# Reordering the tails of the second half and moving half of the next stage's first unit into them

## What was changed

- `TailNorm` replaces `Renorm` in `JoinTail`: the first half of each row of `M` is squared and weighed one column group earlier, so that only the second half is left after the last units; the rows of `X` are turned by a matrix product with a diagonal matrix of the inverse norms, in place of scaling and a transpose.
- In `gemm_seven` the first group is turned ahead of the last two products (2 and 3) of the last unit; after these follow a column tile of the next stage's first product for that group's tokens, the turn of the second group, and another column tile.
- The next stage does only the second group's half of these two tiles, plainly; for `swiglu_up` this takes the place of the first unit of seven block products.
- The final gain comes through the weight ring; `hT` and `mixedT` are allocated around the second expert stage and lent to it as two of its weight slots, in place of two slots of its own.

```diff
+class TailNorm(Renorm):
+    HALF = D // 2
...
+    def early_square(self, act, g):
+        for q, n, t in self.rows(g):
+            self.square(act, self.M(t)[:, :self.HALF], self.early_ss, n, self.sem["early_squared"])
+    def early_weigh(self, dve, g):
...
+            dve.tensor_tensor(self.M(t)[:, :self.HALF], self.M(t)[:, :self.HALF], self.gain[:, :self.HALF], ALU.mult) \
+                .then_inc(self.sem["early_gained"], 1)
...
+    def make_diagonal(self, dve, g):
+        dve.wait_ge(self.sem["inverse"], g + 1)
+        for q, n, t in self.rows(g):
+            dve.tensor_scalar(self.diagonal[:, n, :], self.core.ident[:], self.inv[:, n:n + 1], None, ALU.mult) \
+                .then_inc(self.sem["diagonal"], 1)
+    def turn(self, pe, g):
+        for q, n, t in self.rows(g):
+            pe.wait_ge(self.sem["diagonal"], n + 1)
+            for i in range(2):
+                for k in range(4):
+                    c = (4 * i + k) * P
+                    last = pe.matmul(self.bank(g, q, i)[:, k * P:(k + 1) * P], self.X(t)[:, c:c + P],
+                                     self.diagonal[:, n, :], start=True, stop=True)
+                last.then_inc(self.sem["turned"], 1)
...
 # norm_twice
-            sp.dma_start(gain, gain_source.partition_broadcast(P)).then_inc(gain_loaded, 16)
             core.ring.feed(sp, last_load)
...
-            dve.wait_ge(gain_loaded, 16)
+            core.ring.wait(dve, "final_gain")
...
 # gemm_seven, PE
                 for x in PRODUCT_ORDER:
+                    if renews and u == u0 + 1 and x == 2:
+                        steps.turn(pe, 0)
...
+            if renews:
+                tail.begin_next(pe, steps, 0)
+                steps.turn(pe, 1)
+                tail.begin_next(pe, steps, 1)
 # gemm_seven, ACT
+                if renews and u == u0 + 1:
+                    steps.pre_square(act, 0)
+                    steps.pre_root(act, 0)
                 act.wait_ge(product, after(u, 1))
...
+                if joins and 0 <= u - 1 - halves < pairs:
+                    rows_ready_early(act, u - 1)
+                    steps.early_square(act, u - 1 - halves)
+                if renews and g == 1:
+                    steps.move_on_scalar(act, 0)
...
+            if renews:
+                steps.pre_square(act, 1)
+                steps.pre_root(act, 1)
+                steps.move_on_scalar(act, 1)
 # gemm_seven, DVE
+                if renews and u == u0 + 1:
+                    steps.pre_inverse(dve, 0)
+                    steps.make_diagonal(dve, 0)
+                    steps.move_on_vector(dve, 0)
                 if u:
                     combine(u)
...
+                if joins and 0 <= u - 1 - halves < pairs:
+                    if u - 1 == halves:
+                        tail.wait_loaded(dve)
+                    steps.early_weigh(dve, u - 1 - halves)
...
+            if renews:
+                steps.pre_inverse(dve, 1)
+                steps.make_diagonal(dve, 1)
+                steps.move_on_vector(dve, 1)
...
+def token_half(core, pe, hT, w, c, g):
+    out = core.bank[c][:].rearrange("p (q g n) -> p q g n", q=2, n=P)[:, :, g, :]
+    for k in range(KT):
+        last = pe.matmul(out, w[:, k, c * P:(c + 1) * P],
+                         hT[:, k, :].rearrange("p (q g n) -> p q g n", q=2, n=P)[:, :, g, :],
+                         start=(k == 0), stop=(k == KT - 1))
+    return last
...
+    def begin_next(self, pe, steps, c):
+        if c == 0:
+            steps.wait_moved(pe, 0)
+            self.core.ring.wait(pe, self.following)
+        token_half(self.core, pe, self.hT, self.core.ring.view(self.following), c, 0)
...
 # swiglu_up, PE (its other engines start at unit 1, with a Silu of unit 0 from the banks)
+                if u == 0:
+                    for n in range(2):
+                        token_half(core, pe, hT, core.ring.view(name), n, 1).then_inc(plain, 1)
+                    continue
...
 # odd_mix, PE
+                if n < 2:
+                    token_half(core, pe, hT, w, c, 1).then_inc(projected, 1)
+                    return
...
 # plan, after the loads of the second layer's experts
+        if layer:
+            ring.plan("final_gain", dram["final_norm_g"].partition_broadcast(P), slot=ring.slots + EXPERT_SLOTS[layer] - 3)
...
 # program
-                      [kept[:, TX * D:TX * D + SLOT]], X)
-            second_part(core, X, M, out)
+            hT = core.sb(second_layer, "hT", KT, NX)
+            with ExitStack() as even:
+                catT = core.sb(even, "mixedT", KT, NX)
...
+                          [x[:].rearrange("p k n -> p (k n)") for x in (catT, hT)] + [kept[:, TX * D:TX * D + SLOT]], X)
```

More of the change, by code:

```diff
@@ L588, in move_on_vector, with __init__, square, post_square @@
             last.then_inc(self.sem["moved_on_vector"], 1)
+class TailNorm(Renorm):
+    HALF = D // 2
+    POST = ("early_squared", "early_mean", "early_gained") + Renorm.POST
+    PRE = ("squared", "mean", "rooted", "inverse", "diagonal", "turned", "moved_on_scalar", "moved_on_vector")
+    def __init__(self, core, own, sems, groups, X, ready, bank, junk, M, gain, hT=None, factor=None):
+        Renorm.__init__(self, core, own, (), groups, X, ready, bank, junk, hT=None, factor=factor, M=None, gain=gain)
+        self.sem = dict(zip(self.POST + (self.PRE if hT else ()), sems))
+        self.M, self.hT = M, hT
+        n = sum(len(g) for g in groups)
+        self.early_ss, self.post_ss, self.post_rms, self.post_inv = (core.sb(own, x, n) for x in (
+            "early_squares", "post_squares", "post_rms", "post_inverse"))
+        self.diagonal = core.sb(own, "inverse_diagonal", n, P) if hT else None
+    def early_square(self, act, g):
+        for q, n, t in self.rows(g):
+            self.square(act, self.M(t)[:, :self.HALF], self.early_ss, n, self.sem["early_squared"])
+    def early_weigh(self, dve, g):
+        c = self.numbers(g)
+        for q, n, t in self.rows(g):
+            dve.wait_ge(self.sem["early_squared"], n + 1)
+            dve.tensor_tensor(self.M(t)[:, :self.HALF], self.M(t)[:, :self.HALF], self.gain[:, :self.HALF], ALU.mult) \
+                .then_inc(self.sem["early_gained"], 1)
+        dve.tensor_scalar(self.early_ss[:, c], self.early_ss[:, c], 1.0 / D, EPS, ALU.mult, ALU.add) \
+            .then_inc(self.sem["early_mean"], 1)
+    def square(self, act, source, sums, n, sem):
+        if self.junked:
+            act.wait_ge(*self.junked)
+        act.activation(self.junk[:, :source.shape[-1]], source, ACT.Square, accum_out=sums[:, n:n + 1]).then_inc(sem, 1)
+        self.junked = (sem, n + 1)
+    def post_square(self, act, g):
+        for q, n, t in self.rows(g):
+            self.ready(act, g, q)
+            self.square(act, self.M(t)[:, self.HALF:], self.post_ss, n, self.sem["post_squared"])
+    def weigh(self, dve, rows):
+        for q, n, t in rows:
+            dve.wait_ge(self.sem["post_squared"], n + 1)
+            dve.tensor_tensor(self.M(t)[:, self.HALF:], self.M(t)[:, self.HALF:], self.gain[:, self.HALF:], ALU.mult) \
+                .then_inc(self.sem["gained"], 1)
+    def post_inverse(self, dve, g):
+        c = self.numbers(g)
+        self.weigh(dve, self.rows(g)[:-1])
+        dve.wait_ge(self.sem["post_squared"], c.stop)
+        dve.wait_ge(self.sem["early_mean"], g + 1)
+        dve.scalar_tensor_tensor(out=self.post_ss[:, c], in0=self.post_ss[:, c], scalar=1.0 / D, in1=self.early_ss[:, c],
+                                 op0=ALU.mult, op1=ALU.add).then_inc(self.sem["post_mean"], 1)
+        self.weigh(dve, self.rows(g)[-1:])
+        dve.wait_ge(self.sem["post_rooted"], g + 1)
+        dve.reciprocal(self.post_inv[:, c], self.post_rms[:, c]).then_inc(self.sem["post_inverse"], 1)
+    def join(self, dve, g):
+        dve.wait_ge(self.sem["early_gained"], self.first(g + 1))
+        Renorm.join(self, dve, g)
+    def make_diagonal(self, dve, g):
+        dve.wait_ge(self.sem["inverse"], g + 1)
+        for q, n, t in self.rows(g):
+            dve.tensor_scalar(self.diagonal[:, n, :], self.core.ident[:], self.inv[:, n:n + 1], None, ALU.mult) \
+                .then_inc(self.sem["diagonal"], 1)
+    def turn(self, pe, g):
+        for q, n, t in self.rows(g):
+            pe.wait_ge(self.sem["diagonal"], n + 1)
[5 more added lines that the diff above has]
+                last.then_inc(self.sem["turned"], 1)
+    def wait_moved(self, pe, g):
+        pe.wait_ge(self.sem["moved_on_scalar"], self.first(g + 1))
+        pe.wait_ge(self.sem["moved_on_vector"], self.first(g + 1))
@@ L655, with norm_twice @@
 SEQ0 = NC + 2
-def norm_twice(core, X, M, hT, factor, last_load, gain_source, gain, inv):
-    names = ("gain_loaded", "weighed", "squared", "squared_on_vector", "summed", "rooted", "inverted", "scaled_on_scalar",
+def norm_twice(core, X, M, hT, factor, last_load, gain, inv):
+    names = ("weighed", "squared", "squared_on_vector", "summed", "rooted", "inverted", "scaled_on_scalar",
```

(119 more changed lines are left out.)

## What the kernel has to compute

```python
def second_block(x, ...):
    for layer in range(DEPTH):
        h = rmsnorm(x, mix_pre_g[layer])
        m = even_mixer(h, ...) if layer % 2 == 0 else odd_mixer(h, ...)   # end with "@ w_out"
        x = x + rmsnorm(m, mix_post_g[layer])
        h = rmsnorm(x, ffn_pre_g[layer])
        x = x + rmsnorm(swiglu(h, ...), ffn_post_g[layer])               # ends with "@ w_down"
    return x
```

## The kernel as it stood

| what | value |
|---|---|
| time, median of 3 runs | 4309.14 us (4306.15 to 4310.95) |
| the profiled execution's own time | 4309.26 us |
| its span | 4307.5 us |
| mean granted TensorE clock | 0.955 |
| PE busy | 3828.9 us, 89% of the span |
| DVE busy | 2168.2 us, 50% |
| ACT busy | 895.8 us, 21% |

### Its profile

One profiled execution on the slowest core, in us unless ns is written; L12 is line 12 of the kernel. 1 busy time (PEld: TensorE's weight loads), 2 busy tenths in 40 slices (PEclk: granted clock), 3 DMA queues, 4 the chain that ended last, 5 costly groups with the idle time before them and its releaser, 6 DMA issues. The chain is left out here.

```text
span 4307.5 us, 68143 instructions
## 1 busy us (share of the span) xinstructions
PE 3828.9 (89%) x28492; PEld 2504.5 (58%) x28492; DVE 2168.2 (50%) x4280; ACT 895.8 (21%) x2182; POOL 426.5 (10%) x554
## 2 busy tenths in 40 slices
PE   5988988995999969899899598887989998989998
PEld 3577567772444435565677343333358877458877
DVE  2777577554222216576746433333365455564455
ACT  2244234411000021341621100001230001441000
POOL 0033014100111110340700000000000000000000
PEclk8999999997999989999899799998999999999999
DMA  5510420027999961211311699994112222121221
GB/s 214 191 37 12 167 98 17 21 79 272 386 387 388 386 237 59 75 45 45 133 59 60 264 395 397 399 405 153 57 64 73 74 88 93 39 103 59 88 88 54
DMA packets 244255, 674.39 MB, mean 157 GB/s; under 512 B 16601, under 2 KB 30566, under 8 KB 243950
## 3 DMA queue, kind: packets, MB, share of 16 engines
q1 hardware_dynamic: 233966, 653.26, 40.6%
q0 software_dynamic: 9984, 16.78, 1.8%
HBM read 652.85 MB, written 17.15 MB: 156 GB/s over the span
## 5 line engine op out<-in xcount | busy, mean ns | idle before, releaser
L3548 PE MATMUL bank<-weight_ring_extra_b,xs_b 128*32 128x512 f32 x3024 | 336.2, 594 | 18.7 <-DMA weight_ring_extra_b<-in_moe_w_up 18.7
L2675 PE MATMUL bank<-heads_out_b,swiglu_sums_b 128*128 128x256 f32 x1056 | 235.2, 379 | 4.3 <-DVE swiglu_sums_b L2722 4.3
L3548 PE MATMUL bank<-weight_ring,xs_b 128*32 128x512 f32 x1936 | 220.1, 605 | 16.7 <-DMA weight_ring<-in_moe_w_up 10.5
L3640 ACT ACTIVATE moe_silu_b<-bank 128x256 f32<-128x256 f32 x80 | 25.5, 383 | 967.0 <-PE bank L3548 967.0
L3548 PEld LDWEIGHTS bank<-weight_ring_extra_b,xs_b 128*32 128x32 f32 x3024 | 94.4, 110 | 224.8 <-issue 208.5
L2675 PEld LDWEIGHTS bank<-heads_out_b,swiglu_sums_b 128*128 128x128 f32 x1056 | 200.5, 190 | 32.3 <-issue 5.1
L3651 DVE TENSOR_SCALAR xs_b<-bank,factor_b,mod_b 128x64 f32<-128x64 f32 (+1 forms) x384 | 95.4, 324 | 228.1 <-PE bank L3532 228.1
L3605 PE MATMUL bank<-weight_ring_extra_b,moe_hidT_b 128*32 128x256 f32 x3104 | 175.6, 384 | 9.7 <-DMA weight_ring_extra_b<-in_moe_w_down 8.2
L3692 DVE TENSOR_TENSOR heads_out_b<-heads_out_b,bank 128x256 f32<-128x256 f32 x256 | 90.1, 414 | 173.0 <-PE bank L3585 172.9
L1661 POOL TENSOR_TENSOR d_level_b<-d_low_b,d_mask_b 128x256 f32<-128x256 f32 x144 | 116.4, 837 | 552.3 <-DVE d_far_b L1920 552.0
L2675 PE MATMUL bank<-hT_b,weight_ring 128*128 128x256 f32 x704 | 162.4, 384 | 3.2 <-PEq L192 3.2
(11 more groups left out here) (602 smaller groups left out, 7761.6 us busy)
## 6 DMA issues: line engine op xcount, KB each, us to landing
weight_ring_extra_b<-in_moe_w_down SPq DMA_DIRECT2D x38, 2048.0 KB
weight_ring_extra_b<-in_moe_w_gate SPq DMA_DIRECT2D x75, 1024.0 KB
weight_ring_extra_b<-in_moe_w_up SPq DMA_DIRECT2D x75, 1024.0 KB
weight_ring<-in_ada_w SPq DMA_DIRECT2D x24, 2048.0 KB
weight_ring<-in_moe_w_gate SPq DMA_DIRECT2D x48, 1024.0 KB
weight_ring<-in_moe_w_up SPq DMA_DIRECT2D x48, 1024.0 KB
weight_ring<-in_moe_w_down SPq DMA_DIRECT2D x21, 2048.0 KB
weight_ring<-in_ssd_w_in SPq DMA_DIRECT2D x12, 2048.0 KB
```

The costliest lines, as they stand in the source:

```text
L2675: last = pe.matmul(out, lhs[:, k, :], rhs[:, k, :], start=(k == 0), stop=(k == HK - 1))
L3548: last = pe.matmul(in_bank(g)[lanes[c], :], xs[:, e % 2, kt, g * GROUP:(g + 1) * GROUP], w[:, k, :, c * COLS:(c + 1) * COLS], start=(kt == 0),
L3640: last = act.activation(sl[:, g, :], in_bank(g)[:, 0:COLS], ACT.Silu)
```

## Timing with the edit

The edit hardly moved the run time (-0.35%).

| what | before | after |
|---|---|---|
| time, median (11 runs each) | 4309.14 us (4303.51 to 4333.62) | 4297.64 us (4285.84 to 4304.78) |
| ratio after to before | | 0.9965, 95% interval 0.9952 to 0.9979 |
| the profiled execution's own time | 4309.26 us | 4301.19 us |
| its span | 4307.5 us | 4299.5 us |
| start of the second half (its first square of X) | 2956.17 us | 2963.72 us |

A forecast was written before the change was run, and what follows sets the result against it. TensorE was taken as bound in the tails by waits through ACT and DVE; gains of 5, 2 and 5 us there, 3.7 at the opening and 1.4 last made 17, so 4292, plus one for added work: 4293 us, range 4286 to 4302.

The forecast's parts named there:

- added work: Whole kernel: one us allowed for work added to DVE and ACT, taking the forecast from 4292 to 4293 us.
- products ending near 3217.5 us: First tail: with the first group's turn inside the last unit, the products end near 3217.5 us, not 3212.50.
- Idle of 33.4 us ahead of the turns: Tails: TensorE waits on a chain through ACT and DVE, idling 33.4 us before the three pairs of turns.
- A turn of 32 instructions: First group's turn inside the last unit: 3.7 us at 0.12 us per instruction, after a stall of about 1.5 us.
- The second diagonal: First tail: comes about 9 us after the products end, not 14, near 3226.3, through half rows and no scaling.
- About 5 us of idle: First tail, ahead of the second turn: 5 us of idle lets the clock fall, so that turn takes about 5.5 us.
- First and third tail: First tail's unit ends near 3243, 5 us earlier; the third tail is alike, 5 us.
- Second tail: Gains 2 us, with a longer stall before the first turn and a following stage that saved no sums.
- The longer stall: Second tail: a longer stall before the first turn, one of two reasons for a gain of only 2 us.
- Opening: Opening of the second half: DVE no longer waits 3.7 us of its 4.89 for the gain.
- last tail: Last tail of the kernel: half rows give about 1.4 us.

## Looking back

### Why the prediction was right, and where it missed

The forecast was 4293 us by 17 us of gain, one of which it held back for added work; measured were 4297.64 us as a median, 11.5 us below the kernel before, and a ratio of 0.9965, about 15 us. In the traces the second half, the only part whose work changed, became 15.5 us shorter. That the profiled execution gained only 8.0 us need not be an effect of the change: it entered the second half 7.5 us late, while two other executions with the same lent weight slots entered it at 2956.1 and 2956.6 us, like the kernel before (2956.2). Part of the gap between 11.5 and 15.5 us may lie in that first part too; the runs do not settle it.

**The main cause.** The column tiles of the next stage's first product carry the gain. With the tiles alone taken out, and the half rows, diagonals and early turn kept, the kernel took 4309.62 us, 12 us more than with them and a ratio to before of 1.001 (0.9999 to 1.002). In its profiled execution, the slowest of ten, the second half was 21.1 us longer than with them. They pay twice: one tile fills idle time of PE while ACT and DVE finish the second group (idle 5.4 us, not 8.9, ahead of the second turn of the first tail), and the next stage is left with 32 instructions and no wait for sums in place of 56 with a wait of 3.7 us. The half rows may add to it: with the rows of the result squared and weighed whole again, the second half of one execution was 9.7 us longer, but the median only 1.7 us, within the scatter. The final norm's gain vector, loaded ahead of its stage, is worth 3.8 us: loaded in the stage again, it put the opening's first turn 10.35 us behind the first square, not 6.54.

**What works against it.** The first group's turn inside the last unit costs time. It stands ahead of the two last products, and the second group's whole chain waits for those. Put behind them, with its moves behind the second group's root, it brought the kernel to 4277.58 us, 20 us less than the changed kernel by the medians, and the second half was 16.5 us shorter by the traces. The prediction counted this cost into its sum (products ending near 3217.5 us in the first tail, not 3212.5), but did not see that it is larger than the net gain of the three tails in which the turn stands, 9.4 us by the traces.

Point by point, what was forecast ahead of the colon and what was measured behind it:

- Idle of 33.4 us ahead of the turns bounds the tails: right; it fell to 21.8 us.
- A turn of 32 instructions takes 3.7 us at full clock, with 1.5 us of stall before it: 3.84 and 0.83 us in the first tail (32 times the 0.12 us that it worked from is 3.84 too).
- The second diagonal about 9 us after the last products: the second turn started 9.05 us after the last products gave way to the first tile (3229.81 less 3220.76).
- About 5 us of idle let the clock fall again, so the second turn takes 5.5 us: idle 5.4, 5.9 and 5.2 us, turns 6.45, 5.55 and 5.64 us. The granted clock was 0.56, near its half level, in the stretch of the first tail's second turn, and 1.00 in the tile behind it. The Trainium skill, "TensorE: Matmul & The Clock Gate", section "What's actually happening", says that "the default state is throttled, and activity releases the throttle"; this stretch agrees.
- First and third tail 5 us each: 4.2 and 5.3. The first lost 0.9 us in the second turn (6.45 us, not 5.5).
- Second tail 2 us: this step failed; it gained nothing (-0.1 us). The longer stall was foreseen and came (3.7 us), but the first turn behind it, for which the sum had only a turn at full clock, 3.7 us, took 5.46 at a granted clock of 0.68. As the turn stands ahead of the last products, these 1.7 us delay them and all that follows. The rest of the missing 2.1 us, some 0.4, was not traced.
- Opening 3.7, last tail 1.4: 3.8 and 2.1.

So the mechanism held in the opening, the first, the third and the last tail. That the sum came within 2 us of the 15.3 us of the traces is in part luck: the last tail's 0.7 us above its forecast made up for a third of what the second tail missed.

The Trainium skill, "Perfetto Trace Analysis", section "Transposes", advises to do a logical transpose by a transpose and not by a standard matmul. On PE the traces agree: 16 blocks by the diagonal took 3.84 us, by transposes 1.91, both at full clock. What the diagonal saves on ACT and DVE (in the first tail, scaling of 1.15 and 0.75 us before against diagonals of 0.48) was not tried by itself, so whether it pays in sum stays open.

### What to carry to other kernels

Where a tail is a chain of small steps on other engines, look for work of the next stage that needs only what is ready, and give it to the idle engine between the links; here that was worth 12 us by the medians, and 21 us in one pair of traces. Before placing something early on that engine, ask what stands behind it in the queue: the turn was ready ahead of the last products, but these were the head of the next chain, and letting them go first was worth another 20 us by the medians, 16.5 us by the traces. Judge a change of a third of a per cent by aligned stretches of the traces besides the medians: the part of this kernel ahead of the changed tails moved by more than the change did. But a trace is one execution, and where it and the medians disagree by several us, as they do here for two of the variants, the size stays open.

### What the runs showed of the hardware

- The same turn after the same idle time ran at two speeds: in the second tail, after 3.68 us of idle, 32 instructions took 5.46 us in the changed kernel (granted clock 0.68) and 3.84 us in the kernel without the column tiles (1.00). The length of the idle time alone did not fix the clock.
- The part ahead of the second half, whose work the change leaves alone, differed among executions by up to 17 us at its end (2956.1 to 2972.9 us in six profiles), more than the change is worth. The changed kernel's execution was already 10.6 us late at the first turn of 16 blocks near 970 us (978.69 against 968.12), in code that the change leaves alone. From about 597 to 970 us the executions that entered the second half at 2963.7, 2965.4 and 2972.9 us fell 7.6 to 11.2 us behind the kernel before, the other two 0.0 and 4.3. In the stretch from 600 to 900 us the granted clock was 0.94 or 0.95 in these three, and 0.97 or 0.98 in the other three. What set the clock there is open.
